# Twelve normed tiles turned on TensorE, six tile buffers in w_out, and moved weight loads in one layer of a hybrid trunk

**Profile.** The page is one execution under the profiler, slowest core; times in us unless marked ns, Lnnn a source line. Parts: engine busy times, 40 slices in busy tenths (PEclk is TensorE's granted clock), DMA queues, the critical chain, the costliest instruction groups (busy, mean ns, idle before and its releaser), DMA issues.

```text
span 2536.6 us, 38779 instructions; the slowest of 8 cores (2508.1 to 2536.6 us)
## 1 busy us (share of the span) xinstructions
PE 2311.8 (91%) x12848; PEld 1110.9 (44%) x12848; DVE 1230.2 (48%) x1974; ACT 872.9 (34%) x1524; POOL 564.7 (22%) x862
## 2 busy tenths in 40 slices
PE   1799999999999999997888887797999889999998
PEld 0344444444444444444444444544444334444443
DVE  2564333566566652434666666544121444334346
ACT  2111111245555552214666666755211221111113
POOL 2100000111111111433555555232344210000002
PEclk9999999999999999998999999998999989999999
DMA  9803330663352423223121112688112792321303
GB/s 214 139 8 50 50 51 3 133 141 57 56 76 38 71 51 58 43 42 61 25 48 26 26 26 64 89 115 142 26 26 34 141 158 34 50 35 16 50 1 133
DMA packets 281248, 165.35 MB, mean 65 GB/s; under 512 B 196448, under 2 KB 271584, under 8 KB 280928
## 3 DMA queue, kind: packets, MB, share of 16 engines
q0 software_dynamic: 76032, 76.55, 20.6%
q1 hardware_dynamic: 201424, 73.22, 14.7%
q10 hardware_dynamic: 3600, 13.11, 2.0%
HBM read 175.42 MB, written 16.78 MB: 76 GB/s over the span
## 4 chain that ended last, share of the span: by engine, by line
PE 73%; DMA 7%; DVE 6%; issue 3%; DVEq 3%; POOL 3%; ACT 3%; SPq 1%; ACTq 0%; POOLq 0%
PE pp L464 12%; PE pp L489 12%; PE pp L472 12%; PE pp L701 8%; DMA sb_HT<-sb_AR 4%; PE pp L1823 4%; PE pp L942 4%; PE pp L697 4%; PE pp L1167 4%; PE pp L1845 2%; PE pp L1843 2%; DMA sb_AR<-sb_AR 2%; PE pp L926 2%; PE pp L1218 2%; ACT sb_W L1253 1%
## 5 line engine op out<-in xcount | busy, mean ns | idle before, releaser
L464 PE MATMUL pp<-sb_HT,sb_W 128*128 128x512 bf16 x1408 | 337.6, 383 | 57.1 <-DMA sb_HT<-sb_AR 57.1
L515 ACT ACTIVATE sb_AR<-pp 128x512 f32<-128x512 f32 x176 | 105.1, 597 | 789.9 <-PE pp L464 789.9
L472 PE MATMUL pp<-sb_HT,sb_W 128*128 128x512 bf16 x1408 | 335.0, 381 | 2.8 <-DVE sb_X L1953 2.8
L489 PE MATMUL pp<-sb_W,sb_MT 128*128 128x512 bf16 x1408 | 317.0, 380 | 10.5 <-DVE sb_X L557 8.3
L551 DVE TENSOR_TENSOR sb_MT<-sb_AR,pp 128x512 bf16<-128x512 f32 x176 | 120.9, 687 | 408.3 <-PE pp L472 406.8
L557 DVE SCALAR_TENSOR_TENSOR sb_X<-pp,sb_X 128x512 f32<-128x512 f32 x384 | 259.5, 690 | 53.0 <-PE pp L489 52.9
L1253 ACT ACTIVATE sb_W<-pp 128x1024 bf16<-128x1024 f32 (+1 forms) x320 | 265.0, 908 | 36.2 <-PE pp L1196 21.4
L464 PEld LDWEIGHTS pp<-sb_HT,sb_W 128*128 128x128 bf16 x1408 | 138.6, 99 | 227.0 <-issue 64.4
L701 PE MATMUL pp<-sb_W,sb_HT 128*128 128x512 bf16 x1024 | 232.4, 381 | 0.0
L1167 PE MATMUL pp<-sb_W,sb_HT 128*128 128x512 bf16 (+1 forms) x1024 | 194.9, 337 | 30.8 <-DVE sb_X L1294 14.5
L489 PEld LDWEIGHTS pp<-sb_W,sb_MT 128*128 128x128 bf16 x1408 | 136.1, 98 | 183.5 <-issue 25.3
(11 more groups left out here) (167 smaller groups left out, 2945.0 us busy)
## 6 DMA issues: line engine op xcount, KB each, us to landing
sb_W<-out POOLq DMA_DIRECT2D x16, 768.0 KB, 7.2
sb_W<-ffn_g POOLq DMA_DIRECT2D x10, 1024.0 KB, 11.7
sb_W<-ffn_u POOLq DMA_DIRECT2D x10, 1024.0 KB, 14.0
sb_W<-ffn_d POOLq DMA_DIRECT2D x10, 1024.0 KB, 9.4
xs<-sb_X SPq DMA_DIRECT2D x16, 512.0 KB, 4.0
y<-sb_MT SPq DMA_DIRECT2D x16, 512.0 KB, 2.6
sb_AR<-xs ACTq DMA_DIRECT2D x13, 512.0 KB, 8.9
sb_X<-x ACTq DMA_DIRECT2D x12, 512.0 KB, 9.2
```

Source lines behind the costliest of these rows:

```text
L464: ins = e.matmul(ps[u % 2], wg[:, kk, c * 128:(c + 1) * 128], k.HT[:, kk, tb * 512:(tb + 1) * 512], start=kk == 0, stop=kk == 7)
L472: ins = e.matmul(ps[2 + u % 2], wu[:, kk, c * 128:(c + 1) * 128], k.HT[:, kk, tb * 512:(tb + 1) * 512], start=kk == 0, stop=kk == 7)
L489: ins = e.matmul(ps[4 + o % 4], self.AT[p % 2][:, c, j // 2 * 128:(j // 2 + 1) * 128], wd[:, c, j % 2 * 512:(j % 2 + 1) * 512], start=c == ...
L515: e.activation(self.SG[u % 3], k.ps[u % 2], AF.Silu).then_inc(k.sem("f_sg"), 1)
```

**Old kernel.**

| what | value |
|---|---|
| median of 3 runs | 2538.35 us (2535.16 to 2545.45) |
| profiled execution | 2538.68 us, slowest core's span 2536.6 us |
| spans of the 8 cores | 2508.1 to 2536.6 us |
| TensorE (PE) busy | 2311.8 us, 91% |
| VectorE (DVE), ScalarE (ACT), GpSimd (POOL) busy | 48%, 34%, 22% |
| PE idle at L464 (`first`) until a transposed tile landed | 57.1 us in 4 waits, longest 47.5 us |
| chain that ended last | PE 73%, DMA 7% (`sb_HT<-sb_AR` 4%), DVE 6% |
| one ScalarE activation of 128x1024 from PSUM (L1253) | 908 ns |
| one VectorE scaling of a tile (L330) | 1283 ns |
| granted PE clock, 41 to 80 us and 1990 to 2067 us | 0.87 and 0.89 |

**Reference program.**

```python
h = x + 0.5 * swiglu(rms(x, ffn1_norm), ...)        # width 1024 -> 2816 -> 1024
n = rms(h, mix_norm)
A = retention(n) @ ret_w_o                          # 4 heads, dk 256, dv 512
B = diff_attention(n) @ diff_w_o                    # 8 heads, 2x64 q/k, v 128
C = mem_attention(n, mem) @ mem_w_o                 # 4 heads of 256, 256 memory tokens
merged = g0 * A + g1 * B + g2 * C                   # g = sigmoid(gates(n) + b)
h = h + merged @ w_out
h = h + 0.5 * swiglu(rms(h, ffn2_norm), ...)
y = rms(h, final_norm)
# rms(x, w) = x * rsqrt(mean(x*x) + 1e-6) * w ; swiglu = (silu(h@wg) * (h@wu)) @ wd
```

**Patch.** In the first `Ffn`, tiles 0 to 11 no longer go through the transposing DMA: TensorE multiplies each eighth of the tile by an identity into PSUM (`flip`), and ScalarE copies it into `HT` (`flipped`). Tiles 12 to 15 keep the DMA. The scaling of the tiles on VectorE and the squares on ScalarE stand at other places between `mul`, `add` and `silu`; the gain is loaded second, and a tile of x is asked for one step earlier. In `WOut` the tiles 0 to 11 go through six buffers `XN`, the other four through three; the three new ones lie where `Ffn` keeps its silus, so its ScalarE first waits for the transposes of tiles 9 to 11. The weight loads 2 and 3 of the second `Ffn` are issued when the last product of `w_out` has ended, in front of 4 and 5, and no longer at tiles 8 and 12; load 1 moves from tile 3 to tile 12.

```diff
-        self.XN = [self.bf("AR", 6144 + i * 2048, [128, 1024]) for i in range(3)]
+        self.XN = [self.bf("AR", (6144, 8192, 10240, 0, 2048, 4096)[i], [128, 1024]) for i in range(6)]
+        self.ident = self.bf("AR", 30464, [128, 128])
...
-        for t in range(4):
+        self.load(e, 0)
+        e.dma_start(out=k.gain, in_=k.dr["g_ffn1"]).then_inc(k.sem("n_gain0"), 16)
+        for t in range(1, 4):
             self.load(e, t)
-        e.dma_start(out=k.gain, in_=k.dr["g_ffn1"]).then_inc(k.sem("n_gain0"), 16)
...
+FLIPS = 12
+def xn_place(n):
+    if n < 32:
+        return n % 3
+    return (n - 32) % 6 if n < 44 else (n - 44) % 3
...
+    def read(self, e, n):
+        if n < FLIPS:
+            e.wait_ge(self.k.sem("n_fp"), n + 1)
+        else:
+            b = xn_place(n)
+            e.wait_ge(self.k.sem(f"n_ht{b}"), 16 * sum(1 for m in range(FLIPS, n + 1) if xn_place(m) == b))
...
-        if n >= 3:
-            e.wait_ge(k.sem(f"n_ht{n % 3}"), 16 * (n // 3))
+        earlier = [m for m in range(n) if xn_place(m) == xn_place(n)]
+        if earlier:
+            self.read(e, earlier[-1])
...
+    def flip(self, e, t):
+        k = self.k
+        e.wait_ge(k.sem("n_xn"), t + 1)
+        if t == 0:
+            e.wait_ge(k.sem("n_id"), 16)
+        if t >= 2:
+            e.wait_ge(k.sem("n_fe"), t - 1)
+        for j in range(8):
+            ins = e.matmul(k.pp[2 + t % 2][:, j * 128:(j + 1) * 128], k.XN[xn_place(t)][:, j * 128:(j + 1) * 128], k.ident,
+                           start=j % 4 == 0, stop=j % 4 == 3)
+        ins.then_inc(k.sem("n_fp"), 1)
+
+    def flipped(self, e, t):
+        k = self.k
+        e.wait_ge(k.sem("n_fp"), t + 1)
+        e.activation(k.HT[:, :, t * 128:(t + 1) * 128], k.pp[2 + t % 2].rearrange("p (a b) -> p a b", a=8), AF.Copy
+                     ).then_inc(k.sem("n_fe"), 1)
...
     def pe(self, e):
         for p, (g, tb) in enumerate(self.pieces):
+            if self.i == 0 and p == 0:
+                for t in range(4):
+                    self.before.flip(e, t)
...
+                if self.i == 0 and p == 0:
+                    for t in (4 + 2 * c, 5 + 2 * c):
+                        self.before.flip(e, t)
+                if self.i == 0 and p == 1 and c == 1:
+                    e.wait_ge(self.k.sem("f_x"), 8)
+                    for t in range(8, FLIPS):
+                        self.before.flip(e, t)
...
-            for t in range(8):
+            for t in range(7):
                 self.square_x(e, t)
+                if 0 < t < 4:
+                    self.before.flipped(e, t - 1)
+                if t == 3:
+                    self.before.flipped(e, 3)
+        else:
+            for n in range(41, 44):
+                self.before.read(e, n)
...
-                if self.i == 0 and g == 0 and tb < 2:
-                    self.before.scale(e, 8 + tb * 4 + 2 * c, k.gain)
-                    self.before.scale(e, 9 + tb * 4 + 2 * c, k.gain)
+                if self.i == 0 and p < 3 and (p, c) != (2, 1):
+                    self.before.scale(e, 6 + 4 * p + 2 * c, k.gain)
+                    self.before.scale(e, 7 + 4 * p + 2 * c, k.gain)
...
-            if t in (3, 8, 12):
-                ffn.loads.start(e, (3, 8, 12).index(t) + 1)
+            if t == 12:
+                ffn.loads.start(e, 1)
         e.wait_ge(k.sem("wo_p"), 32)
-        for n in (4, 5):
+        for n in range(2, 6):
             ffn.loads.start(e, n)
```

More of the change, by code:

```diff
@@ L143, in _prep_consts @@
     c["rdec"] = cc.reshape(128, 32).astype(np.float32)
+    c["ident"] = np.eye(128, dtype=np.float32)
     c["g512"] = [float(g ** 512) for g in gam]
@@ L264, in load @@
         k = self.k
-        e.dma_start(out=k.X[:, t, :], in_=k.dr["x"][t * 128:(t + 1) * 128, :]).then_inc(k.sem(f"c_x{t}"), 16)
+        e.dma_start(out=k.X[:, t, :], in_=k.dr["x"][t * 128:(t + 1) * 128, :]).then_inc(k.sem(f"c_x{t % 8}"), 16)
     def sp(self, e):
         k = self.k
-        for t in range(4):
+        self.load(e, 0)
+        e.dma_start(out=k.gain, in_=k.dr["g_ffn1"]).then_inc(k.sem("n_gain0"), 16)
+        for t in range(1, 4):
             self.load(e, t)
-        e.dma_start(out=k.gain, in_=k.dr["g_ffn1"]).then_inc(k.sem("n_gain0"), 16)
         e.dma_start(out=self.LAM, in_=k.dr["lam"]).then_inc(k.sem("c_lam"), 16)
@@ L327, in scale @@
             e.wait_ge(k.sem(f"n_gain{self.i}"), 16)
-        if n >= 3:
-            e.wait_ge(k.sem(f"n_ht{n % 3}"), 16 * (n // 3))
-        e.scalar_tensor_tensor(k.XN[n % 3], k.X[:, t, :], k.rs[:, n:n + 1], gain, ALU.mult, ALU.mult
+        earlier = [m for m in range(n) if xn_place(m) == xn_place(n)]
+        if earlier:
+            self.read(e, earlier[-1])
+        e.scalar_tensor_tensor(k.XN[xn_place(n)], k.X[:, t, :], k.rs[:, n:n + 1], gain, ALU.mult, ALU.mult
                                ).then_inc(k.sem("n_xn"), 1)
@@ L335, in turn @@
         e.wait_ge(k.sem("n_xn"), n + 1)
-        e.dma_start_transpose(out=k.HT[:, :, t * 128:(t + 1) * 128], in_=k.XN[n % 3]).then_inc(k.sem(f"n_ht{n % 3}"), 16)
+        e.dma_start_transpose(out=k.HT[:, :, t * 128:(t + 1) * 128], in_=k.XN[xn_place(n)]
+                              ).then_inc(k.sem(f"n_ht{xn_place(n)}"), 16)
+    def flip(self, e, t):
[14 more added lines that the diff above has]
+                     ).then_inc(k.sem("n_fe"), 1)
     def ready(self, e, t):
         n = self.i * NT + t
-        e.wait_ge(self.k.sem(f"n_ht{n % 3}"), 16 * (n // 3 + 1))
+        if n < FLIPS:
+            e.wait_ge(self.k.sem("n_fe"), n + 1)
+        else:
+            self.read(e, n)
     def last(self, e, t, gain, out):
@@ L483, in second @@
         e.wait_ge(k.sem("f_at"), self.unit(p, nch - 1) + 1)
+        if self.i == 0 and p < 2:
+            e.wait_ge(k.sem("n_fe"), (8, FLIPS)[p])
         for j in range(8):
@@ L521, in square_x @@
     def square_x(self, e, t):
-        e.wait_ge(self.k.sem(f"c_x{t}"), 16)
-        if t > 0 and t + 3 < NT:
-            self.consts.load(e, t + 3)
+        e.wait_ge(self.k.sem(f"c_x{t % 8}"), 16 * (t // 8 + 1))
+        if t + 4 < NT:
+            self.consts.load(e, t + 4)
         self.before.square(e, t)
@@ L533, in act @@
                 self.silu(e, p, c)
-                if self.i == 0 and g == 0 and tb < 2:
-                    self.square_x(e, 8 + tb * 4 + 2 * c)
-                    self.square_x(e, 9 + tb * 4 + 2 * c)
+                if self.i == 0 and p == 0:
+                    self.before.flipped(e, 4 + 2 * c)
+                    if c == 0:
+                        self.square_x(e, 7)
+                    self.before.flipped(e, 5 + 2 * c)
+                if self.i == 0 and p < 3 and (p, c) not in ((0, 0), (2, 1)):
+                    self.square_x(e, 6 + 4 * p + 2 * c)
+                    self.square_x(e, 7 + 4 * p + 2 * c)
+                if self.i == 0 and p == 1 and c == 1:
+                    for t in range(8, FLIPS):
+                        self.before.flipped(e, t)
                 if self.i == 0 and p == 3 and c == 1:
@@ L567, in dve @@
         if self.i == 0:
-            for t in range(8):
+            for t in range(6):
                 self.before.scale(e, t, k.gain)
@@ L613, in pool @@
             self.load(e, 0)
+            e.dma_start(out=k.ident, in_=k.dr["ident"]).then_inc(k.sem("n_id"), 16)
             for t in range(NT):
@@ L632, in sp @@
         if self.i == 0:
-            for t in range(NT):
+            for t in range(FLIPS, NT):
                 self.before.turn(e, t)
@@ L2071 @@
     shared["ret_inv"] = C["ret_inv"]
+    shared["ident"] = C["ident"]
     shared["rope_inv"] = C["rope_inv"]
```

**Outcome.** New time over old: 0.9954, so close to no change.

The kernel after took 2527.7 us in the median of its runs against 2541.14 us before; the ratio of the comparison is 0.9954, 95% interval 0.9935 to 0.9972, so it is faster by some 12 us, where 33 were forecast.

The account below looks back on a forecast made before the run. The prediction took TensorE, 91% busy, to bound the kernel, held up by late-turned normed tiles at the start and in w_out. It summed 2538 - 20 (start) - 13 (w_out) = 2505 us, range 2490 to 2522.

Parts of the forecast that it names:

- 20 us at the start: Start of the kernel: the point where TensorE's steady work begins moves from 119.67 us to near 100 us.
- The first product at 30 us, with the first flips hidden before it: Start: first weight tile, issued near 2 us and landing 28.2 us later, bounds the first product, at 47.48 us before.
- About 17 us of remaining stalls: Start, first product to steady point: about 17 us of stalls remain, among them tiles 12 to 15, each landing in about 8.7 us.
- 8 us for the later flips: Start, after the first product: the eight later flips and their 0.9 us copies cost about 8 us.
- 13 us saved: w_out: six buffers and less traffic remove most waits, ending it at 2043 not 2062.6 us; some 6 us given back.
- 6 us for new waits: w_out: ScalarE's new wait for tiles 9 to 11 and the transposes' own pace give back some 6 us.
- Less traffic: w_out: together with six buffers, removes most of VectorE's buffer wait, up to 11.47 us, and TensorE's 7.68 and 2.76 us hold-ups.
- The feared ways to a slower kernel: Turned tiles still limited by DMA traffic, four weight loads late, flips adding 12 us to TensorE: 2550 us; slower given 0.02.

Follow-up runs that it names:

- start part alone: Kernel after with w_out as before (three buffers, weight loads 2 and 3 at tiles 8 and 12), flips at the start kept: median 2533.3 us, ratio 0.9974.
- w_out part alone: Kernel before with only six buffers, weight loads 2 and 3 moved to the end of w_out and ScalarE's wait for tiles 9 to 11: 2529.47 us, one run.

**Why the prediction was wrong.**

The prediction was 2505 us (2490 to 2522); the kernel took 2527.7 us, a ratio of 0.9954. The direction and the two places were right. Both terms of the forecast sum, 20 us at the start and 13 us in w_out, were too large for the slowest core.

**Main cause of the measured outcome.** The start gives some 7 us to the mean core: with the start part alone the ratio to the kernel before was 0.9974 (0.9953 to 0.9994) and the mean core fell from 2527.3 to 2520.5 us. The w_out part takes another 14 us off the mean core (to 2506.6 us), but the time of the slowest one, which is the metric, fell by some 6 us (2533.3 to 2527.0). In the profiled execution four cores went from the first w_out matmul to the first down product of the next part in 65.6 us, the work alone, while the slowest took 90.0 us, as long as the slowest before (89.7 us). There VectorE no longer waits for transposes (27.4 us before, 2.3 us after) but for the residual's reload (6.0 us before, 35.2 us after), which lands in 15.4 us where a fast core has 4.5 us. With seven eighths of each transpose of w_out left out, all eight cores took 65.6 or 66.4 us and the kernel 2512 us. So on the slow cores the gain of six buffers was turned into a new wait, by the transposes, which slow the reloads beside them. Why only some of the cores are slowed stays open.

**"The first product at 30 us, with the first flips hidden before it": failed, 5.6 us.** The forecast was that the first weight tile bounds the first product and the flips hide before it. It started at 35.58 us. The weights landed 22.6 us after their issue at 1.84 us and bound nothing, and the flips could not hide behind them: the identity was queued behind those weights on GpSimd, and the flips began only when it landed, at 24.93 us. Until then ScalarE stood for 13.70 us at the copy of tile 0, with the squares and the requests for x behind it. With the identity issued first, the flips started at 11.67 us, the weights landed 28.0 us after their issue and did set the first product, at 30.70 us, and the steady point came at 107.32 instead of 113.22 us, on the slowest core of each execution; so the bound was right and the way to it was not. What was missed is a small transfer in an in-order queue behind a large one.

**"About 17 us of remaining stalls" and 8 us for the later flips: mis-sized, some 7.6 us.** From the first product to the steady point it took 77.6 us and not 70: beside 45 us of products, the eight later flips with the waits for their copies took 9.8 us, and 22.8 us were stalls and slow clock. The largest piece is one wait of 12.35 us, until 91.18 us, for tiles 12 to 15. They had been given the 8.7 us of the old landing time; the four now landed in 12.4 us in the median on that core (6.4 to 12.5 us over the cores), and the scaling of the last two stands on VectorE behind eight sums of the piece before. Turning these four on TensorE too brought the steady point to 106.12 us on the slowest core of that execution, but the mean core only 3.6 us.

**"13 us saved" in w_out: wrong for the core that counts, and right for the mean core by luck.** The forecast was that w_out would run at the pace of its products once VectorE no longer waits for a buffer, less 6 us for new waits. The stretch up to the first down product did run so on four cores, in 65.6 us with nothing given back, and on the slowest it gained nothing (90.0 us against 89.7); that the mean comes near 13 us is a mix of the two. The limit was read from one core's waits, and the wait for the residual's reload, then 6.0 us, was given no growth in the sum. With three buffers and the faster start, reloads landed in 7.5 to 8.7 us on all cores and cost VectorE 4.2 to 6.3 us of waiting; with six and the moved weight loads, on the four slow cores of the kernel after, they landed in 10.7 to 15.4 us and cost 20.8 to 35.2 us, with less weight traffic beside them. The term should have been checked against the second wait of the same engine.

**"Less traffic" through the moved loads: right, and more important than it was made.** With the six buffers but the three weight loads put back inside w_out, the kernel took 2549.4 us, a ratio of 1.0035 (1.0007 to 1.0064) to the kernel before; with three buffers, the same weight loads and the same start it took 2533.3 us (0.9974): the buffers without the moved loads cost time. No core then ran the stretch in under 82.7 us. Whether the moved loads would do as well with three buffers was not run.

**The feared ways to a slower kernel did not come.** The later loads did not hold up the next part: from its first down product to the end the slowest core took 459.0 us both before (2077.57 to 2536.6) and after (2069.65 to 2528.7). The twelve flips cost TensorE about 0.6 to 1.0 us each, which the earlier start of the products more than paid for.

The Trainium skill bears on this in "DMA: Bandwidth & Descriptors", section "Queues, rings and completion order": the queues of SP and ACT are rings on the same 16 DMA engines, and each engine takes turns between them by packets. The traces agree as far as they go: the transposes go through SP and 13 of the 16 reloads through ACT, and those went from 15.4 us on the slowest core to 3.4 to 4.1 us on all cores when only the transposes were cut.

**What to carry to other kernels.**

When a wait is removed from an engine, look for the next transfer that the same engine waits for, and ask whether both are DMA transfers in flight at the same time: more buffers let more be in flight, and of the two kernels with six buffers and the faster start only the one with the weight loads moved out of the stretch was faster than the kernel before (0.9954 with them moved, 1.0035 without). With eight cores and the slowest as the metric, read the stretch on every core; a gain that half the cores get moves the mean and hardly the metric. Anything small that opens a chain (an identity, a gain, a flag) belongs ahead of the first big load in its queue, and not only early in the program.

**What the runs showed of the hardware that was not expected.**

The same program has fast and slow cores in w_out within one execution: reloads landed in 4.5 us on core 2 and 15.4 us on core 3, transposes in 4.3 and 19.7 us. In the profile after, each pair of neighbours (0 and 1, 2 and 3, and so on) had one core at 65.6 us and one at 78.3 to 90.0 us, and the late one had entered w_out 6 to 10 us later, each by the time of its own span. Other executions break this: with the w_out part alone both cores of the first two pairs were at 66.7 or 66.9 us, with the identity first both cores of the third pair were late (80.6 and 92.4 us), and there the core that entered 13 us earlier was the slower one of the second pair (86.9 and 69.8 us). What outside the core slows its transfers was not isolated and stays open. The Trainium skill's "HBM Reference" says in its opening lines that HBM is shared between NeuronCore pairs; the pairs of this profile would fit, but the transposes run from SBUF to SBUF and were slowed most, and no run here takes the neighbour away.

With the weight loads put back in w_out, two cores, 0 and 1, were also granted less clock afterwards in the profiled execution. Core 1, by stretches (PE, PEld, DVE, ACT and POOL busy, then the granted clock, DMA share, GB/s):

```profile
2080.00:2180.00 100.00, 100.00 (x382) 40.99 (x381) 40.41 (x63) 9.55 (x16) 1.75 (x2) 0.81 0.16 25
2180.00:2300.00 120.00, 120.00 (x538) 53.51 (x537) 46.56 (x68) 13.14 (x22) 4.37 (x5) 0.96 0.25 38
2300.00:2400.00 100.00, 100.00 (x465) 45.32 (x464) 38.75 (x57) 11.94 (x20) 3.50 (x4) 1.00 0.34 51
```

TensorE was busy all the time and yet had 0.81 of its clock for at least 100 us behind a stretch with 32 us of TensorE waits. It is not a mix of the two usual levels, 1.2 and 2.4 GHz, within that time: every slice of 5 to 20 us from 2080 to 2200 us shows 0.81 on both cores, and eight matmuls follow each other in 2.10 us there, where they take 1.73 us at full clock. The rest of the program took 479.5 us on core 1, where cores without it had 459.1 us. It happened on cores 0 and 1 alone and was not isolated.
